# The order in which the rows of two expert tables are fetched: in blocks of sixteen, or in turns

**Profile.** The page is one execution under the profiler, slowest core; times in us unless marked ns, Lnnn a source line. Parts: engine busy times, 40 slices in busy tenths (PEclk is TensorE's granted clock), DMA queues, the critical chain, the costliest instruction groups (busy, mean ns, idle before and its releaser), DMA issues. The chain is left out here.

```text
span 3826.7 us, 49125 instructions
## 1 busy us (share of the span) xinstructions
PE 3216.6 (84%) x19894; PEld 2492.8 (65%) x19894; DVE 2136.8 (56%) x3126; ACT 1135.3 (30%) x1819; POOL 850.4 (22%) x624
## 2 busy tenths in 40 slices
PE   8999799992665677777777669999998889998999
PEld 8984599891322244333433234998997789898889
DVE  5599755457646454454544341643895755464554
ACT  4473344341111000111010001433444344343453
POOL 1002000004555555545555451000000000000000
PEclk9999999995878888888888889999998889998999
DMA  6544255357999999999999995555341036443334
GB/s 228 179 153 148 94 172 166 109 165 297 370 386 385 385 387 380 387 390 377 390 382 393 387 383 200 167 170 182 122 138 67 2 100 190 138 146 123 111 128 165
DMA packets 174295, 884.01 MB, mean 231 GB/s; under 512 B 24696, under 2 KB 27256, under 8 KB 107520
## 3 DMA queue, kind: packets, MB, share of 16 engines
q0 software_dynamic: 75168, 542.15, 35.6%
q1 hardware_dynamic: 98896, 338.80, 27.2%
q10 hardware_dynamic: 16, 0.02, 0.0%
HBM read 874.59 MB, written 6.31 MB: 230 GB/s over the span
## 5 line engine op out<-in xcount | busy, mean ns | idle before, releaser
L2446 PE MATMUL gather_banks<-gather_expert_rows,gather_spread 128*128 128x512 f32 x2048 | 915.6, 610 | 440.7 <-DMA gather_expert_rows<-in_peer_v,gather_index 440.7
L2446 PEld LDWEIGHTS gather_banks<-gather_expert_rows,gather_spread 128*128 128x128 f32 x2048 | 400.6, 196 | 949.8 <-issue 948.1
L2552 DVE SCALAR_TENSOR_TENSOR gather_expert_rows<-gather_expert_rows,gather_inv_col,gather_hn 128x2048 f32<-128x2048 f32 x256 | 600.1, 2352 | 530.5 <-DMA gather_expert_rows<-in_peer_u,gather_index 518.4
L393 DVE TENSOR_TENSOR held_trailing<-weight_ring,held_leading 128x1024 fp32r<-128x1024 f32 x440 | 536.8, 1226 | 471.1 <-ACT held_leading L388 468.4
L388 ACT ACTIVATE held_leading<-weight_ring 128x1024 fp32r<-128x1024 f32 x440 | 464.2, 1058 | 771.6 <-PE lin_in_acc L559 239.4
L2389 POOL DMA_INDIRECT gather_expert_rows<-in_peer_u,gather_index x256 | 434.0, 1695 | 340.8 <-PE gather_banks L2446 219.6
L2502 ACT ACTIVATE gather_spread<-consts,gather_coef 128x128 f32<-128x128 f32 x256 | 94.5, 397 | 1226.7 <-PE gather_banks L2446 999.7
L2389 POOL DMA_INDIRECT gather_expert_rows<-in_peer_v,gather_index x256 | 337.1, 1317 | 389.3 <-PE gather_banks L2446 337.3
L559 PE MATMUL lin_out_acc<-lin_out_parts,held_leading 128*128 128x256 f32 x1280 | 234.4, 286 | 12.3 <-DVE held_trailing L393 6.5
L559 PEld LDWEIGHTS lin_out_acc<-lin_out_parts,held_leading 128*128 128x128 f32 x1280 | 202.9, 195 | 12.8 <-issue 12.8
L628 POOL TENSOR_TENSOR lin_in_pair<-lin_in_sq 128x256 f32<-128x256 f32 x16 | 18.4, 1147 | 859.3 <-ACT lin_in_sq L603 844.7
(11 more groups left out here) (717 smaller groups left out, 5750.6 us busy)
## 6 DMA issues: line engine op xcount, KB each, us to landing
weight_ring<-in_w_in SPq DMA_DIRECT2D x176, 512.0 KB, 3.5
weight_ring<-in_w_out SPq DMA_DIRECT2D x112, 512.0 KB, 3.6
weight_ring<-in_w_att SPq DMA_DIRECT2D x64, 512.0 KB, 3.5
weight_ring<-in_w_gate SPq DMA_DIRECT2D x40, 512.0 KB, 3.5
weight_ring<-in_w_key SPq DMA_DIRECT2D x32, 512.0 KB, 3.5
weight_ring<-in_w_value SPq DMA_DIRECT2D x32, 512.0 KB, 3.5
weight_ring<-in_w_query SPq DMA_DIRECT2D x32, 512.0 KB, 3.6
weight_ring<-in_w_o SPq DMA_DIRECT2D x32, 512.0 KB, 4.2
```

Source lines behind the costliest of these rows:

```text
L393: return self.nc.vector.tensor_tensor(trailing, x, leading.bitcast(F32), ALU.subtract)
L2446: mm = nc.tensor.matmul(total[:, q], spread[:, i % spreads], rows[:, n % slots, q * WIDE:(q + 1) * WIDE], start=g % PEER_HEADS + j == 0, s ...
L2552: v.scalar_tensor_tensor(out=rows[:, n % slots], in0=rows[:, n % slots], scalar=inv[:, t:t + 1], in1=hn[:, t], op0=ALU.mult, op1=ALU.mult, ...
```

**Timings so far.**

| what | value |
|---|---|
| runs of the kernel before | 3823.63, 3825.18 (median), 3829.86 us |
| the profiled execution, its own time | 3828.43 us |
| span in the profile (first to last instruction) | 3826.7 us |
| TensorE, VectorE, ScalarE, GpSimd busy | 3216.6, 2136.8, 1135.3, 850.4 us |
| mean granted clock of TensorE | 0.914 |
| the expert stage, first request to last product | 888.0 to 2370.7 us |

**Computes.**

```python
def peer(h, w_q, sub_keys, u_tab, v_tab):
    q = (h @ w_q)...                                     # 8 heads, two halves of 64
    s1, i1 = lax.top_k(s[..., 0, :], 16)                 # 16 best of 128 keys, twice
    s2, i2 = lax.top_k(s[..., 1, :], 16)
    top_s, pos = lax.top_k(cand_s, 16)                   # 16 best of the 256 sums
    idx = ...                                            # row numbers, of 16384
    g = jax.nn.softmax(top_s, axis=-1)
    # per token 8 heads x 16 = 128 picks
    u = jnp.take(u_tab, it, axis=0)                      # a row of 2048 for each pick
    act = jax.nn.gelu(jnp.einsum("td,tkd->tk", xt, u))
    v = jnp.take(v_tab, it, axis=0)
    return jnp.einsum("tk,tkd->td", gt * act, v)
```

**Modification.** The picks become the unit of the order. `order` has, for n from 0 on, u of pick n and then v of pick n - 12: twelve u rows first, then u and v in turns, and twelve v rows at the end. With eight slots, from then on u rows have four of them and v rows the other four. The weights (gelu, `weigh`, diagonals) are made for batches of `per = 8` picks, 32 batches; `weigh(b)` stands behind the third u row of the next batch. `on_vector` is split: `search` has all up to the row numbers, and `finish` (the wait for `raised` and the three softmax instructions) is called in `weigh` of every fourth batch. `search` of unit 1 stands ahead of batch 1 (pick 8), and those of units 2 to 7 ahead of batches 4, 8, 12, 16, 20 and 24. The memory products go in sixteen quarters of two weight chunks, ahead of batches 10 to 25; the other pieces are put ahead of batches in the same way.

```diff
-    groups, per, slots, spreads = TILES * PEER_HEADS, TOPK, ROW_SLOTS, 8
-    stream = [(0, "u"), (1, "u")] + [x for g in range(groups) for x in ((g, "v"), (g + 2, "u")) if x[0] < groups]
+    per, lag, slots, spreads = 8, 12, ROW_SLOTS, 8
+    total_picks = TILES * PICKS
+    order = [x for n in range(total_picks + lag) for x in (("u", n), ("v", n - lag)) if 0 <= x[1] < total_picks]
...
-                        stored = {(8, "v"): 0, (11, "u"): 1, (14, "u"): 2, (14, "v"): 3}.get((g, kind))
+                    stored = {18 * per: 0, 20 * per: 1, 26 * per: 2, 28 * per: 3}.get(i) if kind == "u" else None
...
-                        pool.wait_ge(dotted if kind0 == "u" else added, g0 * per + j0 + 1)
+                        pool.wait_ge(dotted if kind_before == "u" else added, i_before + 1)
...
-    HALVES = 2
+    QUARTERS = 4
...
-        for c in range(at * 4, at * 4 + 4):
+        for c in range(at * 2, at * 2 + 2):
...
-                    if 5 <= g <= 12:
-                        memory.on_tensor(pe, g - 5)
+                    if 10 <= b < 26:
+                        memory.on_tensor(pe, b - 10)
...
+                    if b % 4 == 0:
+                        choice.finish(dve, b // 4)
...
-                    u = {1: 1, 2: 2, 4: 3, 6: 4, 8: 5, 10: 6, 12: 7}.get(g)
-                    if u is not None:
-                        choice.on_vector(dve, u)
+                    if b == 1:
+                        choice.search(dve, 1)
+                    elif b % 4 == 0 and 2 <= b // 4 + 1 < choice.UNITS:
+                        choice.search(dve, b // 4 + 1)
...
-                        if j == 2 and g > 0:
-                            weigh(g - 1)
-                weigh(groups - 1)
+                    if i % per == 2 and i > per:
+                        weigh(i // per - 1)
+                weigh(batches - 1)
```

More of the change, by code:

```diff
@@ L2376, in _ @@
             def _(pool):
[L2377 to L2380, removed]
[L2381 to L2383 removed]
+                for n, (kind, i) in enumerate(order):
+                    if kind == "u" and i % (4 * per) == 0:
+                        pool.wait_ge(choice.picked, i // (4 * per) + 1)
+                    stored = {18 * per: 0, 20 * per: 1, 26 * per: 2, 28 * per: 3}.get(i) if kind == "u" else None
+                    if stored is not None:
+                        memory.store(pool, stored)
                     if n >= slots:
[L2385 to L2388 removed]
+                        kind_before, i_before = order[n - slots]
+                        pool.wait_ge(dotted if kind_before == "u" else added, i_before + 1)
+                    t, pick = place(i)
                     nc.gpsimd.indirect_dma_start(rows[:, n % slots], None, a["peer_u" if kind == "u" else "peer_v"],
[L2390 removed]
+                                                 bass.IndirectOffsetOnAxis(ap=index[:, t, pick:pick + 1], axis=0)
                                                  ).then_inc(landed[n % slots], 16)
@@ L2438, in _ @@
                 pe.wait_ge(x_placed, 8)
[L2439 to L2448, removed]
+                for i in range(total_picks):
+                    if i % per == 0:
+                        ahead_of(i // per)
+                    n, pick = at["v", i], i % PICKS
+                    pe.wait_ge(spread_made, i + 1)
+                    lands(pe, n)
+                    for q in range(4):
+                        mm = nc.tensor.matmul(total[:, q], spread[:, i % spreads], rows[:, n % slots, q * WIDE:(q + 1) * WIDE],
+                                              start=pick == 0, stop=pick == PICKS - 1)
+                    mm.then_inc(added, 1)
                 pe.wait_ge(summed, 2)
@@ L2490, in _ @@
                 choice.raise_on_scalar(act, 0)
[L2491 to L2494, removed]
+                for b in range(batches):
+                    ahead_of(b)
+                    t, first = place(b * per)
+                    act.wait_ge(dotted, (b + 1) * per)
                     nc.scalar.activation(curve[:, t, first:first + per], dots[:, t, first:first + per],
                                          ACT.Gelu_apprx_tanh).then_inc(curved, 1)
-                    act.wait_ge(weighed, g + 1)
-                    for j in range(per):
-                        i = g * per + j
+                    act.wait_ge(weighed, b + 1)
+                    for i in range(b * per, (b + 1) * per):
                         if i >= spreads:
```

119 lines of the change are left out of this document (62 added, 57 removed).

**Forecast.** TensorE's 3.43 us per v row against the DMA path's 2.50 was taken to starve v blocks. Losses of 153.3 - 111 - 21 + 18 + 7 over a 1329.4 us floor gave a 1376 us stage, kernel 3719 us, range 3680 to 3790.

**Outcome.** Change in run time: -2.5%.

The changed kernel takes 3733.26 us (median of three runs, 3727.62 to 3734.12) against 3825.18: the ratio is 0.9753, interval 0.9731 to 0.9775. That is 92 us less; 3719 was forecast, 106 less. The profiled execution took 3727.62 us, its span is 3725.8; the execution that gave the median has no trace, so what follows explains the profiled one.

A forecast was written before the change was run, and what follows sets the result against it.

The forecast's parts named there:

- the likeliest case: Whole kernel: the summed forecast of 3719 us, with its own range 3680 to 3755 and chance 0.75.
- What bounds it: Expert stage: v blocks take TensorE 54.9 us against the path's 40, starving the path; 111 us lost in the stage.
- The order, -111: Expert stage's row requests: u and v in turns keep the DMA path at 420 GB/s, saving 111 us.
- The searches: VectorE's seven inner searches: six lose their cover and cost 3 us each, one keeps its 5.6; +18 us.
- The middle, 2: Mid-stage, ScalarE takes the sum and scales features; TensorE stands some 9 us, mostly hidden by slack; +2, bounds 0 and 9.
- A quarter holds up v rows for 7 us, within the 10 to spare; a half, 14 us, would not be.: Memory products on TensorE: sixteen quarters of 7.0 us fit the requests' slack; cost 0, bounds 0 and 3 us each.
- The end, -21: Stage end: thirteen v rows remain, TensorE 44.6 us against the path's 30.0; 14.6 us over instead of 35.5, so -21.
- Softmax later 0, weights for eight picks: Expert stage: finishing softmax later gains nothing by itself, cost 0; the smaller batches' extra gelus and products are hidden.
- Sum: Expert stage: 153.3 - 111 - 21 + 18 + 7 (quarters, additions to stops, middle) leaves 46.7 over 1329.4, so 1376 us.
- the full DMA engines: Rival, expert stage: the DMA engines' 0.95 busy share must be spent whatever the order; kernel 3797 us, chance 0.10.
- The stops cost more: Rival: searches (39 instead of 24), quarters (48 instead of 0) and middle cost their upper bounds; 3789 us, chance 0.07.
- Two of the signs: Profile after, expert stage: 410 GB/s or more in nearly all slices; seven dips under 6 us, each behind a search.

The follow-up runs named there:

- before_half: Kernel before the change, with two of the four column-block products of every v row but each tile's first left out: 3688.73 us, ratio 0.9632.
- blocks4: Changed kernel with rows asked for in blocks of four u and four v instead of turns, still twelve picks behind: 3724.88 us, ratio 0.9736.
- split_search: Changed kernel with VectorE's search cut into seven pieces, one ahead of each of seven u rows: 3697.65 us, ratio 0.966.
- middle_later: Changed kernel with ScalarE making the gelu of batch 16 before taking the first tile's sum, and features one batch later: 3726.61 us, ratio 0.9734.
- halves: Changed kernel with memory products in eight halves, ahead of every second batch from 10 to 24, instead of sixteen quarters: 3725.27 us, ratio 0.9739.
- softmax_inline: Changed kernel with the softmax finished at the end of each search and the exponential asked for one batch earlier: 3732.26 us, ratio 0.9753.
- weights16: Changed kernel with weights made for sixteen picks instead of eight and the second table twenty picks behind: 3738.4 us, ratio 0.9771.
- blocks4_middle: Changed kernel with blocks of four u and four v, and ScalarE's take and feature scaling behind the gelu of batch 16: 3704.37 us, ratio 0.9671.

**Why the prediction was right, and where it wasn't.**

The sign, the mechanism and the size of the main term held; 92 us were measured, 106 forecast, within the likeliest case's own range. By the steps of the prediction:

- **What bounds it.** Right, by before_half: with a lighter v row the old order fills the path. The prediction's 54.9 us for a v block are low, though. TensorE starts each block after a pause, at the lower clock (0.50 from 1240 to 1250 us), and the block takes 57.33 us with its first five products over 1 us each:

```profile
1247.81 57.33 PE L2446 MATMUL gather_banks<-gather_expert_rows,gather_spread 128*128 128x512 f32 x128 [31.17 <-DMA gather_expert_rows<-in_peer_v,gather_index]
```

Fifteen of the sixteen v blocks begin so, and up to 36 of the 111 us (15 x 2.4, an estimate) may be the lower clock's. No run separates it; blocks4 has more such products, 165 against 71, and keeps the path full.
- **The order, -111.** Right. Between disturbances the path carries 420 GB/s, and what stands above the floor is named without any starved block: 1 + 37.9 + 16.8. The 1.7 left over is 0.1% of the stage, spread over the quiet windows.
- **The searches.** The step was right in kind (VectorE's stop, six searches uncovered), its size low. With the refinement and the two scalings on top, the seven stops were forecast at 5.6 + 18 + 3.5 + 2 = 29.1 us and measured 32.9. The first cost 5.7 (forecast 5.6); the three without additions 3.6, 3.4 and 3.0 (3 each); the two with a scaling 5.2 and 4.7 (4 each); and the one with the refinement 7.3 (6.5). The argument behind the 3 us can be seen at unit 4: VectorE stood from 1360.05 us, and the last row in flight landed at 1380.1, the 20 us that were forecast. split_search shows that it is the length of one stop, not VectorE's work, that costs.
- **The middle, 2.** The size was low (4.9), and the step itself failed. "TensorE stands some 9 us, of which the slack hides most" isn't what happened: TensorE had memory products to make while ScalarE took the sum, and stood 3.11 us for the diagonals behind the late gelu. The loss was VectorE's 18.3 us wait for a gelu that ScalarE's program order puts behind the take. middle_later takes it away. The prediction named it nowhere, although the trace of before has it with 16.27 us, where GpSimd had other slots to fill meanwhile.
- **"A quarter holds up v rows for 7 us, within the 10 to spare; a half, 14 us, would not be."** The cost of quarters, 0, was right; the slack was wrong. halves lost nothing with a gap of 14.33 us. The 10 us were the time to a slot's next landing less the shortest request-to-landing time, 5.4 us. What the path needs is only that the rows already in flight last until the next request is out, and in halves the last of them landed 20.7 us after its request's end. The forecast for quarters came true with an argument that would have failed for halves.
- **The end, -21.** Measured 16.8 in place of 14.6, so -18.7. TensorE's part was right: thirteen rows in 44.87 us (44.6 forecast), 15.1 of them behind the last landing. The other 1.7 of the 2.2 us are the path's, whose last row comes in below the full rate.
- **Softmax later 0, weights for eight picks.** Held: softmax_inline is the same within its interval, and weights16 is 6.5 us longer in the stage. (VectorE is idle for 48% of the stage, not 40%.)
- **Sum.** As printed the terms add up to 46.3, not 46.7; the +7 is 7.5 before rounding. The 10.8 us by which the stage is longer than forecast are 3.8 (searches and what stands on them), 2.9 (middle), 2.2 (end), 1.7 over the quiet windows and 0.2 of rounding. The kernel's median is 14 longer than forecast; the other 3 are within what the rest of the program varies.

Of the rivals, the full DMA engines are refuted by 420 GB/s held over the quiet windows. The lower of the two figures that the Trainium skill gives (DMA: Bandwidth & Descriptors, Specifications), 358 GB/s, is passed by the whole stage's mean, 402. TensorE nearly kept its full clock in the turns, 0.97 over the stage. GpSimd wasn't kept from its requests for long: the 512 took 1.3 us each on average, the longest 3.02. That the order has no effect is refuted by the result. "The stops cost more" holds in its first part by 4 us of a possible 15 and not at all in its second, the quarters. Two of the signs that I named didn't come: nine of the fourteen slices are under 410 GB/s, and one dip is over 6 us and an eighth stands at the middle.

**What to carry to other kernels.**

Where two consumers share a ring of fetched tiles and one of them is slower than the transfer, look at the longest run of one kind in the order. Here, with eight slots, blocks of 8 and 4 lost nothing to the slower consumer and blocks of 16 did; strict turns added nothing to that, and took away the pauses in which the faster consumer hid its other work. Then count each engine's longest single stop against the rows that are in flight when requests cease (here six or seven of 2.5 us, not all eight), and cut a longer one into pieces. Last, look for waits that an engine's program order makes between work that looks back and work that looks ahead.

**What the runs showed of the hardware.**

- An indirect request of 128 rows takes GpSimd 0.94 us and follows the last by 0.30, but one begun while VectorE runs a 128x2048 product of two SBUF tiles ends 0.81 us after VectorE's instruction does (227 of 227 in the changed kernel, 216 of 225 in the one before), up to 3.02 us in all. The median v request went from 937 to 1598 ns, but the median u request from 1894 to 937, and GpSimd's busy time in the stage fell from 773 to 686 us.
- The path holds 410 GB/s and more through a gap of 14.33 us in the requests when seven rows are in flight (halves); with six, at the search looked at, it ran dry 13 to 15 us after the last request began.
- A row's median time from request to landing shows how many rows are in flight: 15.9 us with eight slots, 10.9 with six. It doesn't rank orders: blocks of eight and four have 11.5 and 13.8 and shorter stages than turns.
- In blocks of four TensorE's granted clock is lower, 0.88 from 1000 to 1200 us against 0.98 in turns (blocks4_middle). Over its stage TensorE waits for v rows 43 times, 208.0 us in all, in place of 190 times and 265.0, so less often and longer. The stage doesn't show it: the path carries 420 GB/s in that stretch.
